# Near tokens loaded, normalised and projected ahead of the far tokens in the input projection of a one-layer hybrid block

## What was changed

The near 640 tokens get a buffer of their own (`x_near`) and are loaded first; the far 384 (`x_far`) are loaded behind blocks 0 to 3 of w_mod and the first 10 slices of the weights. The sum of squares, its inverse root and the product with it (`norm`) run for the near tokens ahead of the modulation; the gain and the shift are then applied in the split into high and low parts. The far tokens get their own squares, sums, root and split later. TensorE projects near gates and MV tiles 0 to 4 first, then `far_sums`, then the far gates with tile 5, then tiles 6 and 7. The low parts of the far h move from GpSimd to VectorE. Blocks 4 to 11 of the modulation are multiplied later: 4, 5 and 6 beside MK, 7 and 8 beside AK, 9 to 11 beside AV. Some small buffers share the memory of others. ScalarE's table for logarithm and exponential is loaded once, early.

```diff
-S, S_MIX, S_END = 9, 10, 14
+S, S_MIX, S_END = 10, 10, 14
...
     weights(IN_N // 2)
+    weights(IN_N)
     mod(4)
     mod(5)
-    weights(IN_N)
     mod(6)
+    weights(4 * IN_N)
     mod(7)
     mod(8)
-    weights(4 * IN_N)
+    weights(IN_N)
     mod(9)
-    weights(IN_N)
     mod(10)
     mod(11)
...
         @block.sync
         def _(sp):
+            sp.dma_start(cols[:, :], io["cols"]).then_inc(cols_in, 16)
             for j in range(4):
-                sp.dma_start(xT[:, 2 * j:2 * j + 2, :], io["xT"][:, 2 * j:2 * j + 2, :]).then_inc(x_in[j], 16)
+                sp.dma_start(x_near[:, 2 * j:2 * j + 2, :], io["xT"][:, 2 * j:2 * j + 2, 0:NEAR]).then_inc(near_in[j], 16)
+            w.load(sp, PLACE["w", GATE_N + KT])
+            for j in range(4):
+                sp.dma_start(x_far[:, 2 * j:2 * j + 2, :], io["xT"][:, 2 * j:2 * j + 2, NEAR:]).then_inc(far_in[j], 16)
             w.load(sp, PLACE["m", MOD_BLOCKS - 1, KT - 1] + 1)
...
             link = Links(pool, pool_link)
-            def low_far(k):
-                pool.wait_ge(far_shifted, k + 1)
-                pool.tensor_tensor(h_far[:, k, 1, :], xT[:, k, NEAR:], h_far[:, k, 0, :].bitcast(F32), ALU.subtract).then_inc(h_lo_far, 1)
-            w.pool(pool, range(6))
-            for k in range(KT):
-                low_far(k)
-                w.pool(pool, {5: [7], 7: [9]}.get(k, []))
+            pool.wait_ge(h_lo_near, 1)
+            w.pool(pool, range(GATE_N + KT))
...
+            def gates_near(k):
+                if k % 4 == 0:
+                    w.wait_low(pe, k // 4)
+                pe.wait_ge(h_lo_near, k + 1)
+                gate_product(rows[:, 0:BLK], slice(0, BLK), k, h_near, k == 0, k == KT - 1)
+                gate_product(rows[:, BLK:NEAR], slice(BLK, NEAR), k, h_near, k == 0, False)
+            def gates_far(k):
+                pe.wait_ge(h_lo_far, k + 1)
+                mm = gate_product(rows[:, NEAR:TOK], slice(0, FAR), k, h_far, False, k == KT - 1)
+                if k % 4 == 3:
+                    mm.then_inc(w.released, 1)
+            def far_sums():
+                pe.wait_ge(mod_read, 4)
+                for j in range(2):
+                    pe.wait_ge(far_added, 3 * j + 3)
+                    mm = pe.matmul(spare[:, 0:FAR], ones[:, :], sq_sum[j][:, NEAR:], start=(j == 0), stop=(j == 1))
+                mm.then_inc(far_summed, 1)
...
             first, rest = range(KT // 2), range(KT // 2, KT)
             pe.wait_ge(mod_read, 2)
-            mod_slices(3, range(3))
+            row_at = {(0, 3): [0], (1, 1): [1], (1, 3): [2, 3], (2, 1): [4], (2, 3): [5], (3, 1): [6], (3, 3): [7]}
             for k in first:
-                gates([k])
-                for t in range(3):
+                gates_near(k)
+                for t in range(4):
                     token_tile(MV, t, kv_bank(t), False, [k])
-                if k == 0:
-                    mod_slices(3, range(3, 5))
-                if k == 1:
-                    mod_slices(3, range(5, KT))
-                    mod_columns(2, 3)
-            for t in range(3, KV_BANKS):
-                token_tile(MV, t, kv_bank(t), False, first)
-            gates(rest)
-            for t in range(KV_BANKS):
+                    mod_slices(3, row_at.get((k, t), []))
+            token_tile(MV, 4, kv_bank(4), False, [0, 1])
+            mod_columns(2, 3)
+            token_tile(MV, 4, kv_bank(4), False, [2, 3])
+            for k in rest:
+                gates_near(k)
+                mm = token_tile(MV, 0, kv_bank(0), False, [k])
+                if k < KT - 1:
+                    token_tile(MV, 1, kv_bank(1), False, [k])
+            mm.then_inc(kv_done, 1)
+            token_tile(MV, 1, kv_bank(1), False, [KT - 1]).then_inc(kv_done, 1)
+            far_sums()
+            for t in range(2, NT):
                 token_tile(MV, t, kv_bank(t), False, rest).then_inc(kv_done, 1)
-            kv_block(MV, KV_BANKS)
+            pe.wait_ge(kv_read, 1)
+            for k in range(KT):
+                gates_far(k)
+                mm = token_tile(MV, NT, kv_bank(NT), False, [k])
+            mm.then_inc(kv_done, 1)
+            kv_block(MV, NT + 1)
...
             def beside_keys(t):
-                for blocks, at in (((4,), 1), ((5,), 2), ((6,), 4), ((7,), 5), ((8,), TT - 1)):
+                for blocks, at in (((4,), 3), ((5,), 5), ((6,), TT - 1)):
...
+                if t == 0:
+                    mod_columns(8)
                 if t == 2:
+                    mod_columns(9)
+                if t == 3:
                     mod_columns(10)
             mod_columns(11)
...
-            act.dma_start(cols[:, :], io["cols"]).then_inc(cols_in, 16)
             act.wait_ge(cols_in, 16)
             act.activation(csilu[:, :], cols[:, COLS["c"]], ACT.Silu).then_inc(silu_c, 1)
+            act.preload_act_table_set(LOG_AND_EXP)
             for k in range(KT):
-                act.wait_ge(x_in[k // 2], 16)
+                act.wait_ge(near_in[k // 2], 16)
                 if k >= 2:
                     act.wait_ge(added, k // 2)
-                act.activation(sq[k % 2], xT[:, k, :], ACT.Square).then_inc(squared, 1)
...
+                act.activation(sq[k % 2][:, 0:NEAR], x_near[:, k, :], ACT.Square).then_inc(squared, 1)
...
+            act.wait_ge(summed, KT // 2)
+            near = rstd[:, 0:NEAR]
+            link.wait(act.activation(near, two[:, 0:NEAR], ACT.Ln, scale=1.0 / D, bias=keep["eps"][:, 0:1]))
+            act.activation(near, near, ACT.Exp, scale=-0.5).then_inc(rstd_done, 1)
+            mod_row_out(1)
+            w.act(act, range(2))
...
+            def high_near(k):
+                act.wait_ge(normed, k + 1)
+                act.wait_ge(gained, k // 4 + 1)
+                act.activation(h_near[:, k, 0, :], x_near[:, k, :], ACT.Identity, bias=shift_of(k), scale=gain[:, k:k + 1]).then_inc(h_hi, 1)
+            def high_far(k):
+                act.wait_ge(scaled, k + 1)
+                act.activation(h_far[:, k, 0, :], x_far[:, k, :], ACT.Identity, bias=shift_of(k)).then_inc(far_hi, 1)
+            for k in range(KT // 2):
+                high_near(k)
+                if k < 2:
+                    w.act(act, range(2 + 2 * k, 4 + 2 * k))
+            mod_row_out(3)
+            w.act(act, range(6, 7))
+            for k in range(KT // 2, KT):
+                high_near(k)
+                if k < KT - 1:
+                    w.act(act, [k + 3])
+            for k in range(KT):
+                act.wait_ge(far_in[k // 2], 16)
+                if k >= 2:
+                    act.wait_ge(far_added, (0, 1, 3, 4)[k // 2])
+                act.activation(sq[k % 2][:, NEAR:], x_far[:, k, :], ACT.Square).then_inc(far_squared, 1)
             take_v(0)
+            act.wait_ge(far_summed, 1)
+            link.wait(act.activation(rstd[:, NEAR:], spare[:, 0:FAR], ACT.Ln, scale=1.0 / D, bias=keep["eps"][:, 0:1]))
+            act.activation(rstd[:, NEAR:], rstd[:, NEAR:], ACT.Exp, scale=-0.5).then_inc(far_rstd, 1)
+            act.wait_ge(h_lo_near, KT)
...
             take_v(1)
+            for k in range(KT):
+                high_far(k)
+                if k in (2, 4, 6):
+                    take_v(k // 2 + 1)
...
+            def norm(k):
+                dve.tensor_tensor(x_near[:, k, :], x_near[:, k, :], rstd[:, 0:NEAR], ALU.mult).then_inc(normed, 1)
...
+            def low_near(k):
+                dve.wait_ge(normed, k + 1)
+                dve.tensor_scalar(h_now[k % 2], x_near[:, k, :], gain[:, k:k + 1], shift_of(k), ALU.mult, ALU.add).then_inc(shifted, 1)
+                dve.wait_ge(shifted, k + 1)
+                dve.wait_ge(h_hi, k + 1)
+                dve.tensor_tensor(h_near[:, k, 1, :], h_now[k % 2], h_near[:, k, 0, :].bitcast(F32), ALU.subtract).then_inc(h_lo_near, 1)
+            def scale_far(k):
+                dve.scalar_tensor_tensor(out=x_far[:, k, :], in0=x_far[:, k, :], scalar=gain[:, k:k + 1], in1=rstd[:, NEAR:], op0=ALU.mult, op1=ALU.mult)\
                    .then_inc(scaled, 1)
...
+            def low_far(k):
+                dve.wait_ge(scaled, k + 1)
+                dve.wait_ge(far_hi, k + 1)
+                dve.scalar_tensor_tensor(out=h_far[:, k, 1, :], in0=x_far[:, k, :], scalar=shift_of(k), in1=h_far[:, k, 0, :].bitcast(F32),
+                                         op0=ALU.add, op1=ALU.subtract).then_inc(h_lo_far, 1)
...
-            mod_block(0)
-            w.dve(dve, range(4))
+                dve.scalar_tensor_tensor(out=gain[:, at], in0=modc[:, sc1:sc1 + KT // 2], scalar=1.0, in1=cols[:, COLS["gains"]][:, at],
+                                         op0=ALU.add, op1=ALU.mult).then_inc(gained, 1)
+                dve.wait_ge(gained, part + 1)
+            dve.wait_ge(rstd_done, 1)
+            for k in range(KT):
+                mod_block(0, range(k, k + 1))
+                norm(k)
+            w.dve(dve, range(2))
             gain_of(0)
-            dve.wait_ge(rstd_done, 1)
-            scale(0)
```

(191 more changed lines are left out.)

33 lines of the change are left out of this document (2 added, 31 removed).

## What the kernel has to compute

```python
sh1, sc1, g1, sh2, sc2, g2 = adaln(cvec, w_mod, b_mod)      # silu(c) @ w_mod + b_mod, w_mod is 1024 x 6144
h = rmsnorm(x, norm1_g) * (1 + sc1) + sh1
aq, ak, av, mq, mk, mv, mo, gt = jnp.split(h @ w_in, splits, axis=-1)   # seven blocks of 512 columns, 16 gates
# neighbourhood attention on aq, ak, av; two-way mLSTM on mq, mk, mv and the gates gt (a scan over the tokens)
x = x + g1 * (concat(attention, mlstm) @ w_out)
h = rmsnorm(x, norm2_g) * (1 + sc2) + sh2
x = x + g2 * conv_ffn(h, w_up, conv_w, conv_b, w_down)
```

## The kernel as it stood

| | |
|---|---|
| time, median of 3 runs | 494.83 us (494.73 to 496.05) |
| the profiled execution's own time | 492.23 us |
| its span (slowest core; all cores 485.0 to 490.4) | 490.4 us |
| TensorE (PE) busy | 456.5 us, 93% |
| VectorE (DVE) busy | 359.2 us, 73% |
| ScalarE (ACT) busy | 230.1 us, 47% |
| GpSimd (POOL) busy | 66.2 us, 14% |
| moved by DMA | 92.85 MB, 189 GB/s in the mean |

### One profiled run, no edit

How to read it: one execution, slowest core, us unless ns; L and a number is a source line. 1 busy time by engine, 2 the same in 40 slices (tenths; PEclk the granted TensorE clock), 3 DMA queues, 4 the chain that set the end, 5 groups by cost and what they waited for, 6 DMA issues and landing times. The chain is left out here.

```text
span 490.4 us, 7401 instructions; the slowest of 8 cores (485.0 to 490.4 us)
## 1 busy us (share of the span) xinstructions
PE 456.5 (93%) x2741; PEld 382.8 (78%) x2741; DVE 359.2 (73%) x638; ACT 230.1 (47%) x387; POOL 66.2 (14%) x74
## 2 busy tenths in 40 slices
PE   0878999999999999999989989978799999999997
PEld 0314588887888998888868846758799999999997
DVE  1439798685898975667249985653887999999862
ACT  2536271434004764251032335545477768687740
POOL 0006142000000101121063102320000011110000
PEclk9987999999999999999999997999989999999999
DMA  8988838704465893336079234426947677678601
GB/s 227 323 272 264 254 126 245 251 0 173 128 216 171 266 332 132 94 116 221 0 179 188 100 122 132 145 53 210 313 168 290 231 288 268 249 267 267 239 1 51
DMA packets 26355, 92.85 MB, mean 189 GB/s; under 512 B 3012, under 2 KB 3908, under 8 KB 25808
## 3 DMA queue, kind: packets, MB, share of 16 engines
q1 hardware_dynamic: 25440, 90.41, 56.6%
q10 hardware_dynamic: 720, 1.45, 1.0%
q0 software_dynamic: 160, 0.52, 0.3%
HBM read 90.41 MB, written 1.96 MB: 188 GB/s over the span
## 5 line engine op out<-in xcount | busy, mean ns | idle before, releaser
L860 DVE SCALAR_TENSOR_TENSOR pj_mod_acc<-raw_slices,keep_csilu,pj_mod_acc 128x512 f32<-128x512 f32 x70 | 53.1, 759 | 12.7 <-DMA raw_slices<-in_stream 5.9
L313 PE MATMUL fi_acc<-fi_h,late_high_slices 128*128 128x296 f32 x192 | 51.4, 351 | 2.4 <-DVE fi_h L1858 2.4
L310 PE MATMUL fi_acc<-fi_h,late_low_slices 128*128 128x148 f32 x192 | 44.1, 237 | 0.0
L275 DVE TENSOR_TENSOR low_slices<-raw_slices,high_slices 128x512 fp32r<-128x512 f32 x53 | 35.1, 708 | 7.7 <-ACT high_slices L269 7.5
L313 PEld LDWEIGHTS fi_acc<-fi_h,late_high_slices 128*128 128x128 f32 x192 | 37.2, 194 | 2.7 <-DVE fi_h L1858 2.7
L269 ACT ACTIVATE high_slices<-raw_slices 128x512 fp32r<-128x512 f32 x58 | 34.6, 628 | 8.0 <-PE pj_unit L313 3.3
L310 PEld LDWEIGHTS fi_acc<-fi_h,late_low_slices 128*128 128x128 f32 x192 | 37.2, 196 | 0.0
L304 DVE TENSOR_TENSOR late_low_slices<-raw_slices,late_high_slices 128x1024 fp32r<-128x1024 f32 x25 | 30.1, 1220 | 7.9 <-ACT late_high_slices L297 7.5
L313 PE MATMUL fi_acc<-fi_g,late_high_slices 128*128 128x296 f32 x120 | 30.3, 341 | 0.0
L297 ACT ACTIVATE late_high_slices<-raw_slices 128x1024 fp32r<-128x1024 f32 x25 | 26.0, 1050 | 4.9 <-PE fi_acc L313 4.9
L310 PE MATMUL fi_acc<-fi_g,late_low_slices 128*128 128x148 f32 x120 | 27.6, 232 | 0.0
(11 more groups left out here) (311 smaller groups left out, 1256.1 us busy)
## 6 DMA issues: line engine op xcount, KB each, us to landing
raw_slices<-in_stream SPq DMA_DIRECT2D x116, 512.0 KB, 6.2
more_raw_slices<-in_stream SPq DMA_DIRECT2D x35, 512.0 KB, 6.6
tokens<-in_xT SPq DMA_DIRECT2D x4, 1024.0 KB, 12.8
mx_bias<-in_bias SPq DMA_DIRECT2D x8, 384.0 KB, 3.5
fi_x<-in_x_own SPq DMA_DIRECT2D x1, 592.0 KB, 5.7
mx_state<-in_start SPq DMA_DIRECT2D x1, 516.0 KB, 4.3
out_new_state<-mx_state SPq DMA_DIRECT2D x1, 516.0 KB
out_new_v<-values SPq DMA_DIRECT2D x1, 512.0 KB
```

The lines of the kernel that those rows point to most:

```text
L275: return eng.tensor_tensor(lo, self.raw_at(PLACE["w", i]), hi.bitcast(F32), ALU.subtract)
L310: low = lambda: pe.matmul(out[:, 0:n], a[1], b[:, 0, :], start=False, stop=False)
L313: mm = pe.matmul(out, a[0], b, start=first, stop=last)
L860: dve.scalar_tensor_tensor(out=to, in0=raw, scalar=csilu[:, k:k + 1], in1=to, op0=ALU.mult, op1=ALU.add).then_inc(w.mod_used, 1)
```

## Forecast, written ahead of the run

TensorE hardly idles from about 60 us, so the time follows when it can go on; an earlier start but uncovered chain puts MK about 4.5 us later, idle perhaps another microsecond: 499.0 us, 493.0 to 504.5.

## Timing with the edit

The edit cost 6.2% of the run time.

| | before | after |
|---|---|---|
| time, median | 495.44 us (494.73 to 497.29) | 526.61 us (523.09 to 529.05) |
| ratio to before | | 1.0615, 95% interval 1.0555 to 1.0675 |
| the profiled execution's span | 490.4 us | 521.3 us |
| TensorE busy | 456.5 us, 93% | 463.4 us, 89% |
| mean granted clock, by core | 0.973 to 0.984 | 0.946 to 0.967 |

The changed kernel is 31 us slower, 30.9 us by the spans. The experiments ran on other chips, so each is read as its distance from the kernel before beside it (31.2 us for the changed kernel).

A forecast was written before the change was run, and what follows sets the result against it.

The forecast's parts named there:

- The start: At the first projection product: fewer tokens loaded and normalised first bring it to 36 to 38 us, about 9 us earlier.
- The chain's mechanism: Ahead of MK: late gate rows leave tiles 6 and 7, 10.9 us, to cover about 21; TensorE idles 8 to 10 us.
- The size of the MV stage: First product to MK: 65 us carried over, gates 11 us before the end, waits add 3 to 5: 94 to 96 us.
- The waits that it named: In the MV stage: far_sums waits for the far squares, near k 4 for its gain; 3 to 5 us together.
- case for a faster kernel: Far squares run ahead without a wait, gates complete near 89 us, MK starts at 109 us: 492.5 us; faster 0.22.
- fit into VectorE's slack: Modulation blocks moved later on VectorE fit into its idle time there; no cost was counted.
- The cost of idle time: On TensorE: the added idle may cost another microsecond through a lower rate of products.
- The rival: From VectorE's order run: too much VectorE work in any order, or clock and loads; under 5 us gained; no chance given.

The follow-up runs named there:

- Both edits of order: The changed kernel with VectorE's blocks and AV's low parts reordered and all far gate products ahead of MV tile 5: 511.9 us beside 499.59 us of the kernel before.

## Looking back

### Why the prediction was right in its direction and wrong in its size

The prediction was 499.0 us (493.0 to 504.5); the kernel before takes 495.4 us and the changed one 526.6 us. The main cause is that two of the change's reorderings (the far gates late, beside tile 5, and blocks 7 and 8 late, beside AK) put VectorE's work in front of the weights' low parts that TensorE needs next: the wait at AV's first product (13.1 us and the slow products behind it) and the wait at MK's first (8.5 us); the projection of MV, which became 12.9 us longer, used up the 6.7 us won at the start and 6.1 us more.

**The start was right in kind and too large by 2 to 4 us.** The first product was put at 36 to 38 us; it came at 39.19 us, 6.7 us earlier than before (5.2 us in the median of the cores), where about 9 were counted.

**The chain's mechanism was right.** The prediction said that the gate rows, complete only beside tile 5, leave two tiles, 10.9 us, to cover a chain of about 21 us. (Its 0.68 us for a step of a tile is a little under the 0.71 us that three steps in 2.13 us give; it changed nothing: from the gates to MV's end lay 11.8 us.) The trace shows the chain starting right behind the last far gate product (105.61 us), and MK's first product waiting 8.5 us for the low parts, where 8 to 10 us were forecast. With the far gate products drawn together ahead of tile 5 the chain and MK both started 5.3 us earlier and the distance to the kernel before fell from 31.2 to 26.1 us.

**The size of the MV stage was wrong.** The prediction carried 65 us from the kernel before over to the new order and added 3 to 5 us of waits: gates at 94 to 96 us. They were complete at about 105.5 us and MK started at 125.92, not 115 to 116 us. The waits that it named, for far_sums and for near k 4, measured 2.3 and 1.1 us, together inside its 3 to 5 us (so its case for a faster kernel, far squares that run ahead without a wait, did not come about); what it had at nothing were slow products and work that had run ahead of the first product before. The stage took 78.2 us against 65.3 us. From the rows: products at half the rate for 6.3 us at the start and 4.0 us behind the far sums, 4.9 us together (half of 6.3, and 0.43 of 4.0); three of the eight products with block 3 of w_mod, which before ran ahead of the first product, now inside, about 0.87 us each, 2.6 us; the far sums with their wait, from 82.70 to 86.25 us, 3.6 us; waits for near h, 1.4 us; less a wait of 1.0 us and 1.0 us of slow products (granted clock 0.91 from 84 to 94 us) that before had. That is 10.5 of 12.9 us. These shares are read from the trace of the core shown, and no run took them away one by one; 2.4 us has no owner.

**That the moved blocks "fit into VectorE's slack" was wrong, and this was the largest miss.** The prediction put their cost at nothing, by VectorE's idle time alone. The work does fit into that time; its order does not. Block 8 stood ahead of the fifth AK tile's sum and of AV's low parts, and its slices held the raw buffers that AV's weights needed. Two runs show it. The moved blocks alone, put into the kernel before, cost 16.0 us, with 11.9 us of wait at AV (11.9 to 13.8 us by core). The changed kernel with blocks 7 and 8 earlier in VectorE's queue and AV's low parts ahead of the fifth sum lost the wait entirely and 14.1 us of its distance, with the same total of work and the same stream. How much of this is the blocks' place and how much the low parts' was not run apart. Without this wait the kernel is still 17.1 us slower, so the direction does not hang on the miss. The Trainium skill, "Perfetto Trace Analysis", section "Tensor Engine Instruction (MATMUL, LD_WEIGHTS)", calls VectorE and ScalarE strict in the order of their queues; the trace agrees: the square of the fifth AK tile, whose products ended at about 230.9 us, ran at 239.69 us, behind high parts that waited 6.88 us for their load.

**The cost of idle time was too small.** The prediction gave it "another microsecond". In the changed kernel the granted clock behind the two waits is 0.60 and 0.54 for 6.4 and 6.5 us, which loses 2.6 and 3.0 us by these figures, products starting 0.43 us apart in place of 0.23. With 34 and 54 products of no use in the waits the clock there is 1.00, the kernel stands 27.5 us above the kernel before in place of 31.2 us, and the stretch from MK's first product to the mixer's is 4.0 us shorter. The Trainium skill, "TensorE: Matmul & The Clock Gate", section "What's actually happening", has the engine at 1.2 GHz when idle or cold and at 2.4 GHz when warm; these rows agree.

**The rival is ruled out for the larger part.** Were the cause general (more VectorE work, a lower clock, slower loads), a change of order alone would have gained little. Both edits of order together brought the distance from 31.2 to 12.3 us, and their gains added (14.1 and 5.1 against 18.9 us). Of the 12.3 us that stay, the traces (medians of the cores) show a first product 5.8 us earlier, an MV stage 10.7 us longer, 3.5 us more of wait ahead of MK, 3.0 us more from MK to the mixer and 5.1 us more behind it, at a granted clock of 0.96 against 0.98. These are medians of traces from two chips and sum to 16.5 us, not 12.3; no run took them apart, and for the last of them a lower clock is not ruled out as a cause of its own.

### What to carry to other kernels

Work moved "into slack" has to be placed against the next deadline of the engine and against the buffers that it holds, not against a stage's sum: find the next operation that the busiest engine will need and count what now stands ahead of it in each queue between. When an operation whose result feeds a long chain is put later, count what is left behind it to cover the chain. And an interval of the old trace may be carried over only with its start state: here its work had begun before the interval and TensorE was already at the full rate.

### What the runs showed of the hardware

A wait of TensorE costs more than its length: behind waits of 8.5 and 13.1 us products ran at 1.2 GHz for about 5 and 6 us, and even the far sums' wait of 2.3 us, with two slow reductions around it, was followed by 4 us at a granted clock of 0.57. In the kernel before, the stretch from 36.5 to 46 us ran at 0.64 with products of w_mod, and from 45.9 to 65 us, with the projection products, the granted clock was 1.00; in the changed kernel TensorE waited 2.56 us there and the first products took 0.43 us each until 45.5 us. Useless products, 0.23 us each, kept the granted clock at 1.00 across both long waits. With the wait at AV gone by order alone, the stretch behind the mixer's first product had a granted clock of 0.96 against 0.99 and took 5 us more; the cause is open.
